# A hybrid decoder step on one core: the key pages of the paged attention move behind the input projection's tiles

## The chip, the cores and the metric

One core of one Trainium2 chip runs the whole kernel in one launch. The metric is the device time of one execution in microseconds (us). TensorE (PE) multiplies, VectorE (DVE) and ScalarE (ACT) work on vectors, GpSimd (POOL) issues the gathers by index, and SyncE (SP) issues nearly all other DMA transfers, in program order. All data are float32.

## The reference, cut to what matters

One layer runs for 256 prompt tokens and for 8 requests of 4 tokens each that share the weights. `a = RMSNorm(x)`, then one combined projection `a @ w_in` gives, for gated linear attention (GLA), q, k, v and an output gate, and for MoBA (block-sparse attention with 8 heads of 128) q, k and v. The part that the change touches is MoBA of the requests, each with 2048 past tokens in 16 pages of 128 tokens:

```
means = page_sums(cache_k)[page_table] ... / 256      # one mean key per block of two pages
idx   = top_k(q . means, 3)                           # three blocks of 8 per query and head
s     = q . k * scale - slope * distance              # selected blocks and own tokens
out   = softmax(s) @ v
```

After it come the GLA recurrence, prompt attention, an output projection with residual, PEER (16384 experts, 8 heads, top 16: rows of u and v are gathered for every token and expert), a gate per layer embedding `h += sigmoid(h @ w_ple_gate) * (p @ w_ple_proj)` and a last RMSNorm. The kernel also returns the new keys, values and GLA states.

## The kernel before, in words

Every engine has its own instruction list, and semaphores join them. Features lie on partitions, the 288 tokens (256 + 32) on the free axis.

**Projection.** The 48 column tiles of `w_in` (1 MB each, 128 x 2048 float32) are done in two halves. First come the 24 MoBA tiles, in the order v, q, k, over four slots of `wring` (`tiles`, L789; the first four at L801 with raw inputs), ACT copying each result out of its PSUM bank. The 24 GLA tiles are done later, three to each request, each cut in two halves of eight matmuls (`gla_tile`, L888), all through PSUM bank 3.

**Paged attention.** After the MoBA tiles the eight requests are worked through one by one. For each, 16 key pages (512 KB each) come through `kring`, a ring of two halves of four pages, and `pages_scores` (L841) makes the scores of one group of four pages in PSUM bank 0. SP loads the next group into a half when `k_free` says that the group in it is used up. 16 value pages come in pairs through four places of `vring` (`values`, L904; L909 adds the own tokens). The selection runs through DVE and PE in turns: block sums (`block_sums`, L853), top 3 on DVE (L1319 to L1329), mask back (`masks_back`, L859), row maxima (L865), the maximum back (L870), exponentials on ACT (L582), transposes (`turn`, L876 to L880). `own_heads` (L917) turns the result. `request` sets the order on PE: halves of GLA tiles stand between these steps, and so do the key groups of the *next* request, so that DVE's steps have time. SP's order is `request_loads`: value pairs, key groups and GLA weights mixed, one queue.

**End of attention.** The GLA values are transposed (`turn_values(0)`, L825), ACT copies them (L549), and then come the SiLU (L595) and the exponentials of the GLA decays (L598) that open the next stage.

**Tail.** After the gathers of the prompt rows, 16 tiles of the embedding gate (`gate_tile`, L1207) are done, and the last 32 units of PEER's sample rows (`sample_rows`, L1198) stand between them by `ROWS_AFTER`. Each unit needs a gathered 1 MB of `v` rows, in a ring of five that POOL refills when a unit is used, and a small diagonal that ACT makes (L712) from a coefficient of DVE (L1553), which needs a GELU on ACT (L674), which needs dot products with gathered `u` rows on DVE (L1560). After the last unit comes the last product for the sample tokens (L1241).

```
            with pe.Fori(1, NMO // SLOTS) as i:
                tiles(i, 0, aT)
...
            for g in range(NG):
                pages_scores(0, g)
            pages_scores(1, 0)
            block_sums(0)
            request(0, heads=False)
            with pe.Fori(1, DB - 2) as b:
                request(b)
```

Of the kernel before, what the change touches and what calls it, by code (L numbers as in the profile page):

```python
# [37 lines left out]
QG, KG, RG, VG, VM, QM, KM = 0, 4, 8, 16, 24, 32, 40  # L38
# [13 lines left out]
ROWS_AFTER = (0, 0, 0, 0, 0, 0, 0, 0, 3, 3, 3, 3, 3, 3, 3, 3)  # L52
# [33 lines left out]
def program(nc, A, O):  # L86
    ctx = ExitStack()
    with ctx:
# [3 lines left out]
        def sem(name):  # L92
# [30 lines left out]
        vring = ([wring[:, SLOTS - 1, j * 1024:(j + 1) * 1024] for j in range(2)] + [states[:, j, :] for j in (1, 2)] +  # L123
                 [vnat[:, t, 0:1024] for t in range(3)] + [subk[:, :, :].rearrange("p h k -> p (h k)")])
# [14 lines left out]
        kflat = big[:, NIN * N + 3 * D:NIN * N + 3 * D + 8 * 1024]  # L139
        gstate = [kflat[:, i * 1024:(i + 1) * 1024] for i in range(2)]  # L140
# [8 lines left out]
        sbias, sprob, sprobT, so = (late[:, a:b] for a, b in ((0, 512), (512, 1024), (1024, 1536), (1536, 2560)))  # L149
# [9 lines left out]
        psum8 = st[:, 704:712]  # L159

# [92 lines left out]
        def sems(text):  # L253
# [25 lines left out]
        v_in = [sem(f"v_in{i}") for i in range(4)]  # L279
        k_free, v_free = sems("k_free v_free")  # L280
        qp_done, qk_done, sc_out, sx_done, rden_done, pT_mm, pT_out, pv_done, so_out, sot_mm, sot_out = sems(
            "qp_done qk_done sc_out sx_done rden_done pT_mm pT_out pv_done so_out sot_mm sot_out")
        psum_in, bsum_mm, sel_in, sel_mm, max_in, max_mm, top_in, top_mm, den_mm = sems(
            "psum_in bsum_mm sel_in sel_mm max_in max_mm top_in top_mm den_mm")
# [20 lines left out]
        NG = NPG // 4  # L305
        W_OUT, W_PQ = NMO // SLOTS, (NMO + NOUT) // SLOTS
# [19 lines left out]
        def _(sp):  # L326
# [18 lines left out]
            def k_pages(b, *groups):  # L345
                for g in groups:
                    sp.wait_ge(k_free, b * NG + g + 1)
                    for pg in range(4):
                        page = sp.value_load(pages[0:1, bass.ds(b * NPG + g * 4 + pg, 1)], min_val=0, max_val=n_pages - 1)
                        sp.dma_start(kring[:, (g % 2) * 4 + pg, :, :].rearrange("p h k -> p (h k)"),  # L350
                                     A["kT"][bass.ds(page, 1), :, :].rearrange("a p c -> p (a c)")).then_inc(k_in[g % 2], 16)

            def v_pages(b, *pairs):
                for g in pairs:
                    sp.wait_ge(v_free, b * 2 * NG + g + 1)
                    for pg in range(2):
                        page = sp.value_load(pages[0:1, bass.ds(b * NPG + g * 2 + pg, 1)], min_val=0, max_val=n_pages - 1)  # L357
                        sp.dma_start(vring[(g % 4) * 2 + pg],
                                     A["v"][bass.ds(page, 1), :, :].rearrange("a p c -> p (a c)")).then_inc(v_in[g % 4], 16)
# [6 lines left out]
            with sp.Fori(1, NMO // SLOTS) as i:  # L366
                for k in range(SLOTS):
                    sp.wait_ge(w_slots_free, i * SLOTS + k + 1)
                    sp.dma_start(wring[:, k, 0:WT], A["w_in"][bass.ds(i * SLOTS + k + NIN - NMO, 1), :, :]
                                 .rearrange("a p w -> p (a w)")).then_inc(w_in[k], 16)  # L370
            sp.wait_ge(const_in, 16 * NCONST)
            k_pages(0, 0, 1)

            sp.wait_ge(sums_done, 1)
            for dst, src in ((sbias, "sbias"), (sown, "sown"), (rows, "rows"), (torows, "torows"), (alike, "alike")):
                sp.dma_start(dst, A[src]).then_inc(attn_in, 16)
            for j in range(GT3):
                sp.wait_ge(w_slots_free, NMO + j + 1)
                gla_weights(0, j)
            sp.wait_ge(w_slots_free, NMO + SLOTS)  # L380
            k_pages(0, 2, 3)
# [5 lines left out]
            k_pages(1, 0, 1, 2)  # L387

            def request_loads(b, following=True, second=True):

                v_pages(b, 0)
                v_pages(b, 1)
                if following:
                    k_pages(b + 1, 3)
                    gla_weights(b + 1, 0)
                v_pages(b, 2)
                v_pages(b, 3)
                if second:
                    k_pages(b + 2, 0)
                    k_pages(b + 2, 1)  # L400
                if following:
                    gla_weights(b + 1, 1)
                v_pages(b, 4)
                v_pages(b, 5)
                if second:
                    k_pages(b + 2, 2)
                v_pages(b, 6)
                v_pages(b, 7)
                if following:
                    gla_weights(b + 1, 2)  # L410

            with sp.Fori(0, DB - 2) as b:
                request_loads(b)
            request_loads(DB - 2, second=False)
            request_loads(DB - 1, following=False, second=False)
# [113 lines left out]
        def _(act):  # L529
# [14 lines left out]
            def values_out(q0):  # L544
                for t, (lo, n) in enumerate(TT):
                    for q in range(2):
                        m = 6 * (q0 == 0) + 2 * t + q
                        act.wait_ge(vt_done, m + 1)
                        act.activation(vnat[0:n, t, (q0 + q) * 512:(q0 + q + 1) * 512], ps[0:n, m % 4, :], ACT.Copy).then_inc(vt_out, 1)  # L549
# [23 lines left out]
            values_out(2)  # L573
# [5 lines left out]
            with act.Fori(0, DB) as b:  # L579
                gla_out(b, 0)  # L580
                act.wait_ge(sc_out, b + 1)
                act.activation(sprob, sprob, ACT.Exp, bias=small[:, 16:17], accum_out=small[:, 17:18]).then_inc(sx_done, 1)  # L582
                act.activation(sownp, sownp, ACT.Exp, bias=small[0:TS, 16:17], accum_out=small[0:TS, 19:20]).then_inc(sx_done, 1)
                gla_out(b, 1)
# [3 lines left out]
                gla_out(b, 2)  # L588
# [5 lines left out]
            values_out(0)  # L594
# [176 lines left out]
        def _(pe):  # L771
            for s_, n in ((w_slots_free, SLOTS), (banks_free, SLOTS), (k_free, 2), (v_free, 4), (sot_out, 1),
                          (gproj_free, GT3), (gbank_free, 1)):
                pe.sem_inc(s_, n)
# [39 lines left out]
            with pe.Fori(1, NMO // SLOTS) as i:  # L814
                tiles(i, 0, aT)

            def turn_values(q0):

                for t, (lo, n) in enumerate(TT):
                    for q in range(2):  # L820
                        m = 6 * (q0 == 0) + 2 * t + q
                        if m >= 4:
                            pe.wait_ge(vt_out, m - 3)
                        for f in range(4):
                            mm = pe.transpose(ps[0:n, m % 4, f * P:(f + 1) * P], proj[:, VG + 4 * (q0 + q) + f, lo:lo + n], ident[:, :])  # L825
                        mm.then_inc(vt_done, 1)

            pe.wait_ge(banks_free, SLOTS + NMO)
            turn_values(2)
            pe.wait_ge(vt_out, 6)  # L830

            def pages_scores(b, g):
                if g == 0:
                    pe.wait_ge(qp_done, b + 1)
                pe.wait_ge(k_in[g % 2], (b * 2 + g // 2 + 1) * 64)
                for h in range(MH):
                    for j in range(4):  # L840
                        mm = pe.matmul(ps[j * TS:(j + 1) * TS, 0, g * PAGE:(g + 1) * PAGE], qpad[:, h * TS:(h + 1) * TS],  # L841
                                       kring[:, (g % 2) * 4 + j, h, :], start=(h == 0), stop=(h == MH - 1), tile_position=(0, j * TS))
                mm.then_inc(k_free, 1)
                if g == NG - 1:
                    for h in range(MH):
                        mm = pe.matmul(ps[0:TS, 1, 0:TS], qpad[:, h * TS:(h + 1) * TS], proj[:, KM + h, T:N], start=(h == 0), stop=(h == MH - 1))
                    mm.then_inc(qk_done, 1)

            def block_sums(b):

                pe.wait_ge(psum_in, b + 1)
                for a in range(2):
                    mm = pe.matmul(ps[0:TS, 2, a:NBLK:2], rowpair[a], psum8[:, 0:NG], start=True, stop=True)  # L853
# [18 lines left out]
            def turn(b):  # L872
                pe.wait_ge(sx_done, 2 * b + 2)
                then_plain(pe)
                for g in range(NG):
                    pe.transpose(ps[:, 4, g * P:(g + 1) * P], sprob[:, g * PAGE:(g + 1) * PAGE], ident[:, :])  # L876
# [16 lines left out]
            def values(b, early):  # L893
                pe.wait_ge(pT_out, 2 * b + 2)
# [871 lines left out]
```

## Time and profile before

| | us |
|---|---|
| median of 3 runs (lowest to highest) | 2556.48 (2553.47 to 2558.43) |
| the profiled execution, its own time | 2551.35 |
| its span, first to last instruction | 2549.7 |
| PE busy, DVE, POOL, ACT busy | 2089.0, 1139.9, 798.9, 380.2 |
| mean granted TensorE clock | 0.946 of full |

The profile's page shows the shares of the span; the stages differ much, so they are read one by one. On the time axis of the profiled execution: norm and first four tiles up to 50, the other MoBA tiles 50 to 205, paged attention with the GLA tiles 205 to 700, GLA and prompt attention 700 to 840, output projection and queries to 1063, gathers of the experts' rows to 2335, the tail to 2550. A granted clock of 1.00 is 2.4 GHz, and half of it is 1.2 GHz; a mean between them is a mix in time.

### The profile page before, as it was taken

How to read it: one execution, taken by the hardware profiler on the slowest of the kernel's cores; microseconds unless marked ns; L12 is line 12 of the kernel's file. 1: busy time of each engine (PE TensorE's matmuls, PEld its weight loads, DVE VectorE, ACT ScalarE, POOL GpSimd, SP SyncE). 2: the span in 40 equal slices, each digit the busy share in tenths (PEclk: the TensorE clock that was granted, in tenths of full speed). 3: DMA queues.
4: the chain of work that ended last, by engine and by line, in shares of the span. 5: the costliest groups of instructions: out<-in, count | busy, mean ns of one | idle time of the engine just before them, and what ended most of it. 6: DMA issues, size and time to landing. Idle time of an engine off the chain costs nothing.

```text
span 2549.7 us, 28024 instructions
## 1 busy us (share of the span) xinstructions
PE 2089.0 (82%) x9920; PEld 1208.3 (47%) x9920; DVE 1139.9 (45%) x2224; ACT 380.2 (15%) x781; POOL 798.9 (31%) x598
## 2 busy tenths in 40 slices
PE   8997899989888999777777777777777777789796
PEld 6775566555567777423222222223223332236664
DVE  4000000110066315876766767664755655434702
ACT  2000001000153001211111111111111111111211
POOL 0000000000000002655555556454644554444421
PEclk9998899998866999999999999999999999999897
DMA  5357899987511335999999999999999999999997
GB/s 203 132 190 278 343 356 361 365 343 281 220 72 67 136 132 202 420 422 421 421 421 421 421 421 421 422 420 410 412 421 421 421 421 421 420 386 389 422 361 280
DMA packets 141209, 860.49 MB, mean 337 GB/s; under 512 B 16465, under 2 KB 17170, under 8 KB 54962
## 3 DMA queue, kind: packets, MB, share of 16 engines
q0 software_dynamic: 85248, 612.41, 58.3%
q1 hardware_dynamic: 55282, 244.40, 25.0%
q10 hardware_dynamic: 576, 2.36, 0.2%
q8 instruction: 58, 0.95, 0.2%
q14 instruction: 45, 0.37, 0.0%
HBM read 849.67 MB, written 9.44 MB: 337 GB/s over the span
## 4 chain that ended last, share of the span: by engine, by line
DMA 38%; PE 37%; issue 6%; DVE 6%; POOL 5%; ACT 4%; SPq 3%; POOLq 0%; ACTq 0%; DVEq 0%
DMA aT<-in_vt,big 16%; DMA wring<-in_vt,big 10%; PE ps L789 10%; PE ps L1182 8%; PE ps L888 6%; DMA big<-in_vt,big 6%; POOL big L499 4%; DVE big L1560 2%; DMA big<-in_u,big 2%; PE ps L841 2%; PE ps L904 2%; PE ps L1207 2%; PE ps L1063 1%; DMA subk<-in_v 1%; SPq L357 1%
## 5 line engine op out<-in xcount | busy, mean ns | idle before, releaser
L1560 DVE CUSTOM_DVE_ANT_0 big<-big 128x2048 f32<-128x2048 f32 x288 | 660.2, 2292 | 227.4 <-DMA big<-in_u,big 196.6
L499 POOL DMA_INDIRECT big<-in_u,big x288 | 436.4, 1515 | 402.4 <-DVE big L1542 174.7
L1182 PE MATMUL ps<-wring 128*128 128x512 f32 x816 | 381.3, 612 | 120.8 <-DMA wring<-in_vt,big 120.8
L1182 PE MATMUL ps<-aT,wring 128*128 128x512 f32 x816 | 376.1, 604 | 120.4 <-DMA aT<-in_vt,big 120.4
L1182 PEld LDWEIGHTS ps<-wring 128*128 128x128 f32 x816 | 150.3, 193 | 348.2 <-issue 202.4
L1182 PEld LDWEIGHTS ps<-aT,wring 128*128 128x128 f32 x816 | 148.4, 191 | 344.2 <-issue 188.4
L1182 PE MATMUL ps<-big,wring 128*128 128x512 f32 x416 | 194.3, 610 | 71.4 <-DMA big<-in_vt,big 71.4
L712 ACT ACTIVATE wring<-ident,big 128x128 f32<-128x128 f32 x256 | 101.8, 400 | 938.7 <-PE ps L1182 938.7
L469 POOL DMA_DIRECT2D big<-in_s x8 | 4.5, 570 | 715.5 <-PE ps L917 695.1
L507 POOL DMA_INDIRECT aT<-in_vt,big x114 | 146.1, 1282 | 193.5 <-PE ps L1182 148.6
L888 PE MATMUL ps<-aT,wring 128*128 128x288 f32 x768 | 202.2, 418 | 1.4 <-ACT big L577 1.4
L507 POOL DMA_INDIRECT wring<-in_vt,big x116 | 130.6, 1126 | 210.4 <-PE ps L1182 144.5
L888 PEld LDWEIGHTS ps<-aT,wring 128*128 128x128 f32 x768 | 144.3, 193 | 54.6 <-issue 17.8
L1182 PEld LDWEIGHTS ps<-big,wring 128*128 128x128 f32 x416 | 76.5, 193 | 187.4 <-issue 108.6
L789 PE MATMUL ps<-aT,wring 128*128 128x288 f32 x640 | 155.4, 406 | 0.0
L789 PEld LDWEIGHTS ps<-aT,wring 128*128 128x128 f32 x640 | 121.6, 190 | 33.6
L507 POOL DMA_INDIRECT big<-in_vt,big x58 | 76.4, 1318 | 91.8 <-PE ps L1182 72.6
L1547 DVE RECIPROCAL states<-states 128x1 f32<-128x1 f32 x24 | 3.9, 164 | 224.3 <-ACT big L668 224.3
L1332 DVE TENSOR_TENSOR xT<-xT,ps 128x512 f32<-128x512 f32 x8 | 5.5, 687 | 207.6 <-PE ps L859 207.6
L789 PE MATMUL ps<-big,wring 128*128 128x288 f32 x384 | 93.3, 406 | 0.0
L841 PE MATMUL ps<-big,states 128*32 128x128 f32 x2048 | 68.5, 290 | 23.0 <-DMA big<-in_kT 22.1
L789 PEld LDWEIGHTS ps<-big,wring 128*128 128x128 f32 x384 | 73.0, 190 | 20.2
(313 smaller groups left out, 2105.6 us busy)
## 6 DMA issues: line engine op xcount, KB each, us to landing
big<-in_kT SPq DMA_DIRECT2D x128, 512.0 KB, 6.1
wring<-in_w_in SPq DMA_DIRECT2D x48, 1024.0 KB, 5.7
big<-in_v SPq DMA_DIRECT2D x48, 512.0 KB, 6.6
wring<-in_v SPq DMA_DIRECT2D x32, 512.0 KB, 5.5
states<-in_v SPq DMA_DIRECT2D x32, 512.0 KB, 5.6
wring<-in_w_out SPq DMA_DIRECT2D x16, 1024.0 KB, 4.8
big<-in_w_ple SPq DMA_DIRECT2D x9, 1024.0 KB, 15.9
subk<-in_v SPq DMA_DIRECT2D x16, 512.0 KB, 7.0
```

The costliest lines, as they stand in the source:

```text
L357: page = sp.value_load(pages[0:1, bass.ds(b * NPG + g * 2 + pg, 1)], min_val=0, max_val=n_pages - 1)
L499: pool.indirect_dma_start(uring[j % UR], None, A["u"], bass.IndirectOffsetOnAxis(ap=eidx[:, j:j + 1], axis=0)).then_inc(u_in[j % UR], 16)
L507: pool.indirect_dma_start(vring2[j % VR], None, A["vt"], bass.IndirectOffsetOnAxis(ap=eidx[:, j:j + 1], axis=0)).then_inc(vt_in[j % VR], 16)
L712: act.activation(diag[:, j % 4, 0:n], token[:, :], ACT.Copy, scale=coef[:, j:j + 1]).then_inc(diag_set, 1)
L789: mm = pe.matmul(ps[:, k, 0:N], wring[:, k, kt * P:(kt + 1) * P], rhs[:, kt, :], start=(kt == 0), stop=(kt == KT - 1))
L841: mm = pe.matmul(ps[j * TS:(j + 1) * TS, 0, g * PAGE:(g + 1) * PAGE], qpad[:, h * TS:(h + 1) * TS], kring[:, (g % 2) * 4 + j, h, :], start ...
L888: mm = pe.matmul(ps[:, 3, 0:N], wring[:, j, kt * P:(kt + 1) * P], aT[:, kt, :], start=(kt == 0), stop=(kt == KT - 1))
L904: mm = pe.matmul(ps[j * TS:(j + 1) * TS, 6 + c, :], sprobT[:, (g // 2) * P + j * TS:(g // 2) * P + (j + 1) * TS], vring[2 * (g % 4) + pg][ ...
L1063: mm = pe.matmul(ps[:, k, 0:N], wring[:, k, kt * P:(kt + 1) * P], proj[:, OT + kt, :], start=(kt == 8), stop=(kt == 7))
L1182: mm = pe.matmul(ps[:, 4 * t + c, :], diag[:, j % 4, :], vring2[j % VR][:, c * 512:(c + 1) * 512], start=(j % P == 0), stop=(j % P == P - ...
L1207: mm = pe.matmul(ps[:, 4 + j % 4, 0:T], homes[j][:, kt * P:(kt + 1) * P], xT[:, kt, 0:T], start=(kt == 0), stop=(kt == KT - 1))
L1560: dve.tensor_tensor_reduce(prod, uring[j % UR], cnat[:, tile_of(j), :], 1.0, 0.0, ALU.mult, ALU.add, hid[:, j:j + 1]).then_inc(u_read, 1)
```

## The change

The MoBA columns are now in the order q, k, v. From the third turn of MoBA tiles on (16 tiles), PE does one whole tile and then two groups of four key pages, so that all 32 groups of the eight requests are scored during the projection. DVE brings each request's scaled and biased scores from PSUM (banks 4 and 5 in turn) into `kept[b]`, eight buffers of 512 columns, and the page sums into `psums`. In the attention stage only the own tokens are scored, and the four value groups (now four pages each, in the space that the key ring had) of one request stand between the selection steps of the *next* one. The loops over the requests are unrolled. The GLA values are transposed among the last value groups. In the tail `ROWS_AFTER` gives rows to tiles 10 to 15 only, 28 in all instead of 24, and one GELU and one coefficient step stand two tiles and one tile later.

```diff
-QG, KG, RG, VG, VM, QM, KM = 0, 4, 8, 16, 24, 32, 40
+QG, KG, RG, VG, QM, KM, VM = 0, 4, 8, 16, 24, 32, 40
-ROWS_AFTER = (0, 0, 0, 0, 0, 0, 0, 0, 3, 3, 3, 3, 3, 3, 3, 3)
+ROWS_AFTER = (0, 0, 0, 0, 0, 0, 0, 0, 0, 0, 3, 5, 5, 5, 5, 5)
...
@@ SP
+            for k in range(SLOTS):
+                moba_weights(1, k)
+            sp.wait_ge(const_in, 16 * NCONST)
+            sp.wait_ge(z_done, 1)
+            k_pages(0, 0)
+            k_pages(1, 1)
+            for k in range(SLOTS):
+                moba_weights(2, k)
...
+            with sp.Fori(2, NMO // SLOTS - 1) as i:
+                for k in range(SLOTS):
+                    for c in range(2):
+                        if c:
+                            moba_weights(i + 1, k)
+                        sp.wait_ge(k_free, i * 8 + (2 * k + c - 15))
+                        k_pages(i * 8 + (2 * k + c - 14), c)
...
+            for b in range(DB):
+                v_pages(4 * b + 2)
+                if b + 2 < DB:
+                    gla_weights(b + 2, 0)
+                v_pages(4 * b + 3)
...
-            sp.wait_ge(v_free, DB * 2 * NG + 4)
+            sp.wait_ge(pT_mm, DB)
...
@@ ACT
+            for b in range(DB):
+                gla_out(b, 0)
+                gla_out(b, 1)
+                probabilities(b)
+                if b:
+                    attended_out(b - 1)
+                probabilities_out(b)
+                gla_out(b, 2)
+            for m in range(6, 10):
+                value_out(m)
+            attended_out(DB - 1)
...
-                if j in (0, 3, 6):
+                if j in (0, 3, 8):
                     gelu(2 * heads + 1 + j // 3)
...
@@ PE
+            with pe.Fori(2, NMO // SLOTS) as i:
+                for k in range(SLOTS):
+                    for half in range(2):
+                        half_tile(i, k, half)
+                    for half in range(2):
+                        pages_scores(i * 2 + (k // 2 - 4), 2 * (k % 2) + half, 4 + k // 2)
...
+            for b in range(-1, DB - 1):
+                nxt = b + 1
+                gla_tile(nxt, 0, 0)
+                own_scores(nxt)
+                block_sums(nxt)
+                if b >= 0:
+                    values(b, 0)
+                gla_tile(nxt, 0, 1)
+                masks_back(nxt)
+                if b >= 0:
+                    values(b, 1)
+                gla_tile(nxt, 1, 0)
+                row_maxima(nxt)
+                if b >= 0:
+                    values(b, 2)
+                gla_tile(nxt, 1, 1)
+                maximum_back(nxt)
+                if b >= 0:
+                    values(b, 3)
+                gla_tile(nxt, 2, 0)
+                turn(nxt)
+                if b >= 0:
+                    own_heads(b)
+                gla_tile(nxt, 2, 1)
+            values(DB - 1, 0)
+            values(DB - 1, 1)
...
+            turn_value(6)
+            turn_value(7)
+            values(DB - 1, 2)
...
+            values(DB - 1, 3)
...
@@ DVE
+            def keep_scores(b):
+                dve.wait_ge(k_free, (b + 1) * NG)
+                bank = ps[:, 4 + b % 2, :]
+                dve.tensor_reduce(psums[:, b * NG:(b + 1) * NG], bank.rearrange("q (g k) -> q g k", k=PAGE), AX.X, ALU.add)
+                dve.scalar_tensor_tensor(out=kept[b], in0=bank, scalar=SCALE, in1=sbias, op0=ALU.mult, op1=ALU.add).then_inc(kept_in, 1)
...
             gated(6)
+            gated(7)
             coefficients(2 * heads + 3)
```

## Rows read from the trace of the kernel before

**Rows 1.** Busy time by window: us, engines' busy us (instructions), clock, DMA share, GB/s

```profile
80.00:128.00 48.00, 48.00 (x199) 37.62 (x198) 0.00 (x0) 2.46 (x6) 0.00 (x0) 1.00 0.37 131
...
255.00:265.00 10.00, 5.33 (x48) 4.09 (x50) 0.35 (x2) 0.00 (x0) 0.00 (x0) 0.87 1.03 415
...
418.00:475.00 57.00, 52.60 (x482) 33.08 (x481) 5.34 (x21) 5.77 (x13) 0.00 (x0) 0.94 0.92 351
```

**Rows 2.** The chain that ended last, first part: start us, us, what

```profile
50.33 155.21 PE ps L789 x640
```

**Rows 3.** The same chain, one request of the paged attention

```profile
416.94 1.83 PE ps L909 x4
418.77 4.08 PE ps L888 x16
422.85 1.89 PE ps L841 x64
...
428.81 0.53 PE ps L859 x4
...
438.24 1.88 PE ps L917 x16
...
444.98 0.31 PE ps L880 x2
...
449.36 1.86 PE ps L904 x16
...
474.75 4.08 PE ps L888 x16
```

**Rows 4.** Timeline of PE: start, us, line, output<-inputs [idle before <-what ended it]

```profile
263.81 3.64 PE L841 MATMUL ps<-big,states 128*32 128x128 f32 x64 [4.67 <-DMA big<-in_kT]
...
458.28 2.77 PE L904 MATMUL ps<-wring,xT 128*32 128x512 f32 x6 [3.52 <-DMA wring<-in_v]
```

**Rows 5.** Timeline of SP's queue: eight key pages issued

```profile
226.21 10.17 SPq L350 DMA_DIRECT2D big<-in_kT  x8
```

**Rows 6.** Source line L350, the key pages: from issue to landing

```profile
DMA to landing us min/median/max: 3.4/6.1/9.9
```

**Rows 7.** Timeline of DVE: first and last step of the top-3 selection

```profile
454.89 0.15 DVE L1319 COPY states<-ps 32x8 f32<-32x8 f32 x1 [7.25 <-PE ps L853]
...
456.70 0.16 DVE L1329 TENSOR_SCALAR states<-states 32x8 f32<-32x8 f32 x1
```

**Rows 8.** Timeline of PE, the end of the last request

```profile
689.18 1.90 PE L909 MATMUL ps<-big,xT 32*32 32x512 f32 x4
```

**Rows 9.** Timeline of ACT, the end of the attention stage

```profile
705.99 1.16 ACT L598 ACTIVATE big<-big 128x1152 f32<-128x1152 f32 x1
```

**Rows 10.** Timeline of PE in the tail

```profile
2400.59 9.77 PE L1207 MATMUL ps<-xT,big 128*128 128x256 f32 x32 [5.80 <-DMA big<-in_w_ple]
2415.92 1.94 PE L1198 MATMUL ps<-wring 128*32 128x512 f32 x8 [5.56 <-ACT wring L712]
...
2425.87 1.94 PE L1198 MATMUL ps<-aT,wring 128*32 128x512 f32 x8 [3.04 <-DMA aT<-in_vt,big]
2427.73 8.16 PE L1207 MATMUL ps<-xT,big 128*128 128x256 f32 x32
```

**Rows 11.** Timeline of ACT in the tail: the GELU moved by the change

```profile
2413.16 0.21 ACT L674 ACTIVATE big<-big 128x8 f32<-128x8 f32 x1 [7.45 <-DVE big L1560]
```

**Rows 12.** The chain that ended last, its last part

```profile
2448.87 7.11 PE ps L1207 x32
2455.97 2.71 PE ps L1198 x24
...
2497.07 5.57 DMA wring<-in_vt,big
...
2504.68 15.21 DMA wring<-in_vt,big
...
2520.02 1.97 PE ps L1198 x8
```

More of the change, by code:

```diff
@@ L343, in weights, with k_pages, v_pages @@
                                  .rearrange("a p w -> p (a w)")).then_inc(w_in[k], 16)
[L345 to L359, printed above, removed]
+            def k_pages(group, ring):
+                for pg in range(4):
+                    page = sp.value_load(pages[0:1, bass.ds(group * 4 + pg, 1)], min_val=0, max_val=n_pages - 1)
+                    sp.dma_start(kring[:, ring * 4 + pg, :, :].rearrange("p h k -> p (h k)"),
+                                 A["kT"][bass.ds(page, 1), :, :].rearrange("a p c -> p (a c)")).then_inc(k_in[ring], 16)
+            def v_pages(group):
+                if group < 2:
+                    sp.wait_ge(k_free, DB * NG - 1 + group)
+                else:
+                    sp.wait_ge(v_free, group - 1)
+                for pg in range(4):
+                    page = sp.value_load(pages[0:1, group * 4 + pg:group * 4 + pg + 1], min_val=0, max_val=n_pages - 1)
+                    sp.dma_start(vpage[(group % 2) * 4 + pg],
+                                 A["v"][bass.ds(page, 1), :, :].rearrange("a p c -> p (a c)")).then_inc(v_in[group % 2], 16)
             def gla_weights(b, j):
@@ L571, in _ @@
                 copy_out(i, 0, proj[:, NIN - NMO:NIN, :])
-            values_out(2)
+            for m in range(6):
+                value_out(m)
             def gla_out(b, j):
@@ L840, in pages_scores, with half_tile @@
                     for j in range(4):
[L841 removed]
+                        mm = pe.matmul(ps[j * TS:(j + 1) * TS, bank, g * PAGE:(g + 1) * PAGE], qpad[:, h * TS:(h + 1) * TS],
                                        kring[:, (g % 2) * 4 + j, h, :], start=(h == 0), stop=(h == MH - 1), tile_position=(0, j * TS))
                 mm.then_inc(k_free, 1)
[L844 to L847, printed above, removed]
+            def half_tile(i, k, half):
+                if not half:
+                    pe.wait_ge(w_in[k], (i + 1) * 16)
+                    pe.wait_ge(banks_free, i * SLOTS + k + 1)
+                for kt in range(KT // 2 * half, KT // 2 * (1 + half)):
+                    mm = pe.matmul(ps[:, k, 0:N], wring[:, k, kt * P:(kt + 1) * P], aT[:, kt, :], start=(kt == 0), stop=(kt == KT - 1))
+                if half:
+                    mm.then_inc(w_slots_free, 1)
@@ L849, in block_sums, with own_scores @@
+            pe.wait_ge(banks_free, SLOTS + NMO)
+            for m in range(6):
+                turn_value(m)
+            pe.wait_ge(vt_out, 6)
+            def own_scores(b):
+                pe.wait_ge(qp_done, DB + b + 1)
+                for h in range(MH):
+                    mm = pe.matmul(ps[0:TS, 0, 0:TS], qpad[:, h * TS:(h + 1) * TS], proj[:, KM + h, T:N], start=(h == 0), stop=(h == MH - 1))
+                mm.then_inc(own_mm, 1)
             def block_sums(b):
-                pe.wait_ge(psum_in, b + 1)
+                pe.wait_ge(kept_in, b + 3)
+                if b:
+                    pe.wait_ge(rden_done, b)
@@ L1345, in heads_out @@
                                 ps[:, 1, TS:2 * TS].rearrange("p (h t) -> p h t", t=TQ)).then_inc(sot_out, 1)
+            dve.wait_ge(banks_free, 3 * SLOTS)
             queries(0)
             dve.wait_ge(attn_in, 80)
-            softmax(0, before=False)
-            with dve.Fori(1, DB - 1) as b:
-                own.enter(b - 1, 11)
+            for b in range(DB):
+                keep_scores(b)
+                queries((b + 1) % DB)
+            for b in range(DB):
                 softmax(b)
-                heads_out(b - 1)
-                own.leave(DB - 2)
-            softmax(DB - 1, after=False)
-            heads_out(DB - 2)
+                if b:
+                    heads_out(b - 1)
             heads_out(DB - 1)
```

235 lines of the change are left out of this document (95 added, 140 removed).

## The prediction, made before the changed kernel ran

> **What bounds the kernel now.** I read the busy time by window first. In the projection PE is busy the whole time at full clock while the transfers run at 131 GB/s and the DMA engines are 0.37 used. In the attention stage it is the other way: 351 GB/s at a share of 0.92, with PE at a clock of 0.94; where the share is full, the same kind of traffic makes 415 GB/s [rows 1]. So one stage has free DMA time, the next has too little of it. The chain of waits gives the sizes. The 20 MoBA tiles take 155.21 us, 7.76 each [rows 2]. One request takes 474.75 - 418.77 = 55.98 us, in which PE has real work for some 46: six GLA halves of 4.08, four key groups of 1.89, four value groups of 1.86, 1.83 for L909, 1.88 for L917, and eight small steps from 0.53 to 0.31 (2.85 together), of which the first and the last stand there [rows 3]. The other 10 us are waits for value pages and what follows them: after a wait of 3.52 us, six matmul records take 2.77 us where a whole value group of 16 took 1.86 [rows 3, 4]. The tail is a chain of its own (below).
>
> **The change, step by step.**
>
> *Projection with keys.* A tile now brings 1.05 MB of weights and eight pages of 0.52 MB: 5.24 MB. Three prices for one tile and its two groups: PE alone 7.76 + 2 x 1.89 = 11.5 us; the transfers alone 5.24 MB / 415 GB/s = 12.6 us; SP's issuing of eight pages 10.2 us [rows 5]. None of the three hides the others fully, because the ring is short. Call the end of a tile's first group 0. SP then issues the first half's pages, weights, the second half's pages: 10.2 us, and the last lands 6.1 later (median, [rows 6]), at 16.3. Then come the second group (1.9), a tile (7.8) and that tile's first group (1.9): 27.8 us for two tiles, 13.9 for one. At the rate of the old attention stage, 351 GB/s, it would be 14.9. I take 14.3, between the two; the ends are 12.6 (transfers never idle) and 16.4 (each tile's second group waits, and what follows runs at half clock as after the waits above; I take 5 us of it, an estimate, in which 2.5 us of work are lost: 13.9 + 2.5). Four tiles without keys, up to 50.33 + 31.0 = 81.4; the first with keys 11.5 (its pages are loaded); 15 x 14.3 = 214.5. End at 307.4 instead of 205.5. So 102 us are added here.
>
> Behind the waiting page groups in PE's order stands the next tile, and in SP's queue, behind the wait for a used half, the weights of the turn after; they are four tiles ahead, so they are not late. DVE's part per request, reduction, scaling and the next queries, has a whole tile of 7.76 us as cover; if it were late, the first group of every second tile would wait. ACT copies each tile's bank out under the next page groups. The reordered columns, `kept` in place of one buffer, and the unrolled loops I cost at nothing: they issue no more work on PE.
>
> *Attention.* The turning of the MoBA values stays as it is, 4.3 us up to the first page group. The first pass has no values: 6 x 4.08 + 2.85 + 0.3 for the block sums = 27.6 us. Seven passes have four value groups (7.4), L909 and L917 (3.7) besides: 38.7, and a new wait: the next pass's first tile uses bank 3 right behind the last tile of this one, so it waits for ACT's copy, which stood under other work before. The trace has no such wait by itself; between 0 and some 2 us I take 0.8. 39.5 x 7 = 276.5. The transfers of a pass are 16 pages and 3 tiles, 11.5 MB, 27.8 us at 415 GB/s, which PE's 39 cover. A value half is refilled while a group, two GLA halves and a small step run, about 10 us; four pages take 5.1 to issue and 3.4 to 6.1 to land [rows 5, 6], so a wait of 0 to 1.2 us each, which I leave at 0 (end: 2.4 a pass, 17 in all). The selection on DVE takes 2.0 us from first to last step [rows 7]; a value group and a GLA half, 5.9 us, cover it, and likewise each later step.
>
> The last request's groups 2 and 3 are asked for only when its groups 0 and 1 are done: 1.86 + 10.2 + 6.1 + 1.86 = 20.0 us to the end of the last group. Sum: 307.4 + 4.3 + 27.6 + 276.5 + 20.0 = 635.8 for the start of L909, which is at 689.18 before [rows 8]: 53.4 us gained. From there to the decay exponentials on ACT there are 16.8 us now [rows 8, 9], in which PE turns the GLA values and ACT copies them after `own_heads`. With that done earlier it is L909, two scaled copies, `own_heads`, the small DVE steps and a table load, an estimate of 11: 5.5 more (0 to 8). What follows (GLA, output projection, gathers) has the same work and only starts earlier.
>
> *Tail.* ACT's GELU at 2413.16 waits 7.45 us for the last dot product, and it stands ahead of the diagonals in ACT's order [rows 11]. So PE, done with tile 8 at 2410.4, stands 5.56 us, and the three units that follow are paid for one by one until the next tile at 2427.73 [rows 10]: 17.3 us for 2.71 us of work [rows 12]. With rows only from tile 10 on, tiles 9 and 10 fill this time, and the units' rows have landed: 14.6 us gained, less what the weights of tiles 9 and 10 are late (0 to 4; their transfers share the full DMA with the gathers). Later, five units stand behind each tile where three did. Five gathers of 1.05 MB need 12.6 us at 415 GB/s, tile and units 7.1 + 4.5 = 11.6, and the ring lets a gather start only when its place is used, so I add 1.5 us to each of five such batches: -7.5. At the end, eight units with waits of 5.57 and 15.21 us for their gathers, from 2497 to 2522, become four: their gathers start in the batch before, so some 15 us instead of 25: +10. Together 17 us (10 to 24).
>
> **Sum.** 53.4 + 5.5 + 17 = 76 us. The profiled execution of 2551.35 would become 2475. The median of the runs, 2556.48, lies 5.1 above that execution, so I forecast 2480.
>
> **Rivals.**
>
> *A. Transfers never idle.* The 415 GB/s window speaks for it, 13.9 by the ring against. 12.6 a tile gives 25 more, no wait for bank 3 6 more, the tail's 24 another 7: 2480 - 38 = 2442.
>
> *B. The clock falls in every tile.* PE now waits some 2 to 4 us for pages once a tile or every second one. After a wait of 4.67 us a key group took 3.64 us instead of 1.89, which is the half clock [rows 3, 4]. For it: these waits recur. Against: they get shorter when PE gets slower. 16.4 a tile costs 15 x 2.1 = 32 more; with slow value halves (17, of which half) and 10 less in the tail, near 2517.
>
> The Trainium skill, page "TensorE: Matmul & The Clock Gate", section "HAM oscillation", tells of a loop in which a DMA wait ahead of every burst makes each burst start at the low clock. By that rule the case is B; the two waits above agree with it, and no row shows such waits in every tile.
>
> *C. Slower: the two halves of the ring fall into one.* SP has one queue. If the reload of the first half starts in effect only when both groups are used, as where a late second half delays the next first one each time, a tile is 11.5 of PE work plus 16.3 of issue and landing, less the 7.76 of the tile that hides it: 20.1. That is 15 x 5.8 = 87 us, and 2480 + 87 = 2567. It decides from 14.3 + 76 / 15 = 19.4 a tile, or 270 GB/s. Against it: the two halves have separate waits, and under the same ring the old stage kept 351 GB/s [rows 1].
>
> *D. The DMA time saved is needed anyway.* If the two refills late in a pass each waited 3.52 us, as one does now [rows 4], seven passes would give back 49: 2529, still faster. Against: the passes ask for 11.5 MB, not 19.9.
>
> **How the numbers follow.** The forecast has 0.62, its own range 2460 to 2500; A 0.16, B 0.13, C 0.04, D 0.05. The range 2442 to 2517 takes in A and B and leaves out C and D. A measurement can tell about 0.2% (5 us) from no change. Faster by more than that are the forecast, A, B and D, 0.96, less 0.03 for unknown costs that add up: 0.02 of it to no change, 0.01 beyond. So faster 0.93, same 0.02, slower 0.04 + 0.01 = 0.05.
>
> **What would show it.** Projection from 81 to some 307 us, with a DMA share over 0.9 and about 14 us between the starts of tiles; key pages as what PE waits for, ahead of the second group of a tile more than of the first. Passes of 39 to 40 us with PE nearly without gaps, a short wait for ACT at each pass's start. L909 of the last request near 636, the decay exponentials near 647. In the tail no PE wait between tiles 8 and 10, and the last unit some 75 us, of which 17 from the tail, earlier. The prediction is wrong if a tile takes over 17 us, if a pass takes over 45, or if the gain before 700 is given back later on the way to the gathers.

## The result, and the profile after

The changed kernel takes 2523.65 us (median of 4 runs, 2520.82 to 2524.38); the kernel before, beside it, 2557.45. The ratio is 0.9864, its 95% interval 0.9843 to 0.9885: faster by 30 to 40 us. The forecast was 2480 with a range of 2442 to 2517: the sign was right, the gain is less than half of what was forecast, and the time lies outside the range. The profiled execution's span fell from 2549.7 to 2522.8, by 26.9 where 76 was forecast.

The rows were read against the steps of the sum. First, busy time by window (columns as in [rows 1]), after, in the projection with keys, the seven passes and the end of the attention:

```profile
112.00:145.00 33.00, 25.34 (x321) 20.05 (x320) 1.44 (x4) 0.82 (x2) 0.00 (x0) 0.90 0.87 333
145.00:176.00 31.00, 25.11 (x321) 19.97 (x320) 1.08 (x3) 0.82 (x2) 0.00 (x0) 0.89 0.87 323
...
365.00:655.75 290.75, 281.26 (x1561) 177.75 (x1561) 29.16 (x132) 29.53 (x76) 0.00 (x0) 0.96 0.74 280
655.75:684.00 28.25, 17.31 (x116) 8.10 (x116) 3.88 (x14) 9.81 (x13) 1.39 (x2) 0.83 0.84 328
```

Each of the first two holds about two tiles. Beside [rows 1] PE is no longer busy all the time (25 of 31 us), its clock is 0.89, and the transfers stand at 323 to 333 GB/s, not at the 415 of a full stretch. Neither PE nor the DMA engines are full, so something alternates between them. The chain of waits, after, shows it (start us, us, what):

```profile
131.88 9.07 DMA big<-in_kT
141.00 3.64 PE ps L845 x64
144.63 8.27 PE ps L854 x32
152.90 1.93 PE ps L845 x64
...
164.58 7.71 DMA big<-in_kT
172.33 3.64 PE ps L845 x64
```

L845 is a group of key pages, L854 a tile. From 141.00 to 172.33 it is one turn of the ring: 31.3 us for two tiles. Between 154.85 and 164.58 the chain runs through SP's issuing of eight pages (9.7). Then the last page takes 7.71 to land, and the group behind it takes 3.64 where the next one takes 1.93. Landing of all key pages, after:

```profile
DMA to landing us min/median/max: 3.4/5.8/9.1
```

The median is close to the 6.1 of [rows 6]. The chain does not hang on the median page but on the last one of the burst: its eight such pieces lie between 7.41 and 9.07. The same stretch by windows, to see the clock:

```profile
134.30:141.00 6.70, 0.01 (x1) 0.01 (x1) 0.00 (x0) 0.00 (x0) 0.00 (x0) 0.81 1.03 416
141.00:144.64 3.64, 3.64 (x65) 3.03 (x65) 0.00 (x0) 0.00 (x0) 0.00 (x0) 0.50 1.05 421
144.64:152.60 7.96, 7.96 (x32) 6.14 (x32) 1.38 (x3) 0.00 (x0) 0.00 (x0) 0.96 0.95 326
```

PE waits 6.7 us, then works a whole group at 0.50 (1.2 of 2.4 GHz) and gets full speed back in the tile.

In the passes, the timeline of PE, after, around the step to the next request (start, us, line, names and shapes, count, [idle before <- what ended it]). L928 is a GLA half, L942 a value group, L948 the own tokens' values, L916 the first small step of the turn, L956 `own_heads`:

```profile
390.97 3.60 PE L942 MATMUL ps<-big,xT 128*32 128x512 f32 x16 [2.00 <-DMA big<-in_v]
394.50 1.90 PE L948 MATMUL ps<-big,xT 32*32 32x512 f32 x4
396.33 4.15 PE L928 MATMUL ps<-aT,wring 128*128 128x288 f32 x16
400.31 0.60 PE L916 MATMUL ps<-ident,big 128*128 128x128 f32 x4
...
401.59 1.95 PE L956 MATMUL ps<-fold,xT 128*128 128x4 f32 x16
403.40 5.82 PE L928 MATMUL ps<-aT,wring 128*128 128x288 f32 x16
```

and by windows:

```profile
400.48:403.40 2.92, 2.92 (x26) 2.68 (x24) 0.17 (x1) 0.67 (x2) 0.00 (x0) 1.00 0.75 293
403.40:409.22 5.82, 5.82 (x18) 3.93 (x17) 0.19 (x1) 0.00 (x0) 0.00 (x0) 0.71 0.00 1
```

The GLA half at 403.40 waits for nothing: PE was busy for the 2.9 us ahead of it, with the small steps of the turn and the sixteen products four columns wide of `own_heads` (L956). Yet it takes 5.82 us at a clock of 0.71 where others take 4.15. Five of the seven passes have such a half (four of 5.82, one of 7.15). Waits for value pages do not tell which: two of the five (at 483.11 and 650.01) stand in passes without such a wait, and a pass with a wait of 1.28 has its half at 4.13. The value group at 390.97, behind a wait of 2.00, ran slowly as well, 3.60 instead of 1.92.

The end of attention, PE and then ACT, after, which answer to [rows 8] and [rows 9]:

```profile
667.81 3.42 PE L942 MATMUL ps<-big,xT 128*32 128x512 f32 x16 [7.39 <-DMA big<-in_v]
...
674.78 1.90 PE L948 MATMUL ps<-big,xT 32*32 32x512 f32 x4
```

```profile
683.67 1.16 ACT L620 ACTIVATE big<-big 128x1152 f32<-128x1152 f32 x1
```

The last own-token values start at 674.78 instead of 689.18, the decay exponentials at 683.67 instead of 705.99: 22.3 us earlier. From there to the first gate tile nothing changes (1633.3 us in both). The tail, after, PE, answering to [rows 10] (L1239 is a gate tile, L1230 a unit):

```profile
2316.96 7.17 PE L1239 MATMUL ps<-xT,wring 128*128 128x256 f32 x32 [2.57 <-DVE xT L1611]
...
2378.19 24.02 PE L1239 MATMUL ps<-xT,big 128*128 128x256 f32 x96 [5.71 <-DMA big<-in_w_ple]
2402.14 1.92 PE L1230 MATMUL ps<-wring 128*32 128x512 f32 x16
...
2412.24 1.06 PE L1230 MATMUL ps<-aT,wring 128*32 128x512 f32 x8
...
2422.37 7.17 PE L1239 MATMUL ps<-xT,big 128*128 128x256 f32 x32
...
2483.06 1.94 PE L1230 MATMUL ps<-big,wring 128*32 128x512 f32 x8 [2.32 <-DMA big<-in_vt,big]
2488.00 1.94 PE L1230 MATMUL ps<-wring 128*32 128x512 f32 x8 [3.00 <-DMA wring<-in_vt,big]
2492.97 1.94 PE L1230 MATMUL ps<-wring 128*32 128x512 f32 x8 [3.03 <-DMA wring<-in_vt,big]
```

and SP's queue beside the last units, where L465 loads gate weights a second time:

```profile
2476.69 4.42 SPq L465 DMA_DIRECT2D aT<-in_w_ple  x2
...
2489.99 5.29 SPq L465 DMA_DIRECT2D wring<-in_w_ple  x2
```

Tiles 8 to 10 now run without a gap (24.02 us). The first batch of five units takes 10.1 us, and the last units come 5 us apart at half the matmul speed, while the second loads of gate weights are under way. From first gate tile to last unit it is 176.0 us, before 180.8: 4.8 gained.

### The profile page after: what moved, and what is told of

Its sections match the earlier page's. It is cut to its first block, busy times and chain, and to the rows that moved or that the text cites. A ratio compares the mean times of both kernels' runs of the same rounds, so it can differ in the third digit from the quotient of the medians.

```text
span 2522.8 us, 27583 instructions
## 1 busy us (share of the span) xinstructions
PE 2067.6 (82%) x9920; PEld 1205.0 (48%) x9920; DVE 1141.7 (45%) x2232; ACT 371.0 (15%) x774; POOL 808.6 (32%) x598
## 3 DMA queue, kind: packets, MB, share of 16 engines
q8 instruction: 62, 1.02, 0.2%
## 4 chain that ended last, share of the span: by engine, by line
DMA 40%; PE 36%; issue 6%; DVE 6%; POOL 5%; ACT 4%; SPq 3%; POOLq 0%; ACTq 0%; DVEq 0%
DMA aT<-in_vt,big 17%; DMA wring<-in_vt,big 9%; PE ps L1214 8%; DMA big<-in_vt,big 7%; PE ps L928 7%; PE ps L811 5%; POOL big L508 4%; DMA big<-in_kT 3%; PE ps L854 3%; DVE big L1597 2%; PE ps L942 2%; PE ps L845 2%; DMA big<-in_u,big 2%; PE ps L1239 2%; DMA big<-in_v 1%
## 5 line engine op out<-in xcount | busy, mean ns | idle before, releaser
L1214 PEld LDWEIGHTS ps<-aT,wring 128*128 128x128 f32 x816 | 148.4, 191 | 345.0 <-issue 195.4
L928 PE MATMUL ps<-aT,wring 128*128 128x288 f32 x768 | 208.5, 427 | 5.4 <-ACT big L586 4.4
L928 PEld LDWEIGHTS ps<-aT,wring 128*128 128x128 f32 x768 | 148.1, 198 | 71.3 <-issue 30.9
L1214 PEld LDWEIGHTS ps<-big,wring 128*128 128x128 f32 x416 | 77.1, 194 | 186.4 <-issue 109.1
L854 PE MATMUL ps<-aT,wring 128*128 128x288 f32 x512 | 129.7, 412 | 0.0
L845 PE MATMUL ps<-big,states 128*32 128x128 f32 x2048 | 74.2, 308 | 49.7 <-DMA big<-in_kT 49.5
L1341 DVE TENSOR_REDUCE states<-ps 128x4 f32<-128x512 f32 x8 | 5.5, 692 | 241.3 <-PE ps L845 241.3
L854 PEld LDWEIGHTS ps<-aT,wring 128*128 128x128 f32 x512 | 97.0, 192 | 29.5 <-issue 3.7
L845 PEld LDWEIGHTS ps<-big,states 128*32 128x32 f32 x2048 | 63.8, 125 | 61.3 <-DMA big<-in_kT 56.0
```

Source lines behind the costliest of these rows:

```text
L845: mm = pe.matmul(ps[j * TS:(j + 1) * TS, bank, g * PAGE:(g + 1) * PAGE], qpad[:, h * TS:(h + 1) * TS], kring[:, (g % 2) * 4 + j, h, :], st ...
L854: mm = pe.matmul(ps[:, k, 0:N], wring[:, k, kt * P:(kt + 1) * P], aT[:, kt, :], start=(kt == 0), stop=(kt == KT - 1))
L928: mm = pe.matmul(ps[:, 3, 0:N], wring[:, j, kt * P:(kt + 1) * P], aT[:, kt, :], start=(kt == 0), stop=(kt == KT - 1))
L1214: mm = pe.matmul(ps[:, 4 * t + c, :], diag[:, j % 4, :], vring2[j % VR][:, c * 512:(c + 1) * 512], start=(j % P == 0), stop=(j % P == P - ...
L1341: dve.tensor_reduce(psums[:, b * NG:(b + 1) * NG], bank.rearrange("q (g k) -> q g k", k=PAGE), AX.X, ALU.add)
```

## The experiments

Two questions were put: what sets the 15.7 us of a tile, and where do the passes and the tail lose? For the first, M names the turn of the ring (a half comes free, SP issues, the last page lands, PE's groups and tile follow) and T the rate of the transfers. For the passes N names the small matmuls. For the tail S says that the gathers set its pace. The start of the turning of the V tiles, right behind the last key group, measures the projection by itself:

| kernel | V turn starts | span | median | ratio to before, 95% |
|---|---|---|---|---|
| after | 332.43 | 2522.8 | 2523.65 | 0.9864 (0.9843 to 0.9885) |
| e1_half_order | 288.43 | 2476.7 | 2479.40 | 0.9681 (0.9655 to 0.9707) |
| e2_weights_last | 300.93 | 2491.9 | 2504.42 | 0.9792 (0.9774 to 0.9810) |
| e3_half_pages | 300.71 | 2487.5 | 2489.09 (one run) | |
| e4_slow_issue | 350.66 | 2541.1 | 2542.75 (one run) | |

**One group behind each half tile** (e1_half_order).

```diff
                     for half in range(2):
                         half_tile(i, k, half)
-                    for half in range(2):
                         pages_scores(i * 2 + (k // 2 - 4), 2 * (k % 2) + half, 4 + k // 2)
```

> One key group behind each half tile instead of two behind the whole tile; everything else as in the changed kernel. Theory M (the ring loop: in the changed kernel two tiles make one loop of SP's issuing of eight pages and a weight tile 10.1 us, landing of the last page 7.7, a group at half clock 3.6, a tile 8.1, a group 1.9: 31.4, measured 31.2, or 15.7 a tile): each half of the ring now has a reload of its own, 4 pages issued 4.7 + landing about 7 + its group 1.9 = 13.6 to 14.3 a tile, with waits of 2 to 3 us ahead of both groups; 20 to 30 us faster, 2495 to 2503. Theory T (the transfers' rate, 5.24 MB at the 335 GB/s of that stage, is the bound): 15.7 a tile as now, 2523. Theory K (the half clock after waits decides): two waits a tile instead of one in two tiles, about 16 a tile, 2528.

A tile takes 12.7 us, 44 us are gained in the projection, and 46 in the span. PE's timeline and one window:

```profile
146.33 1.95 PE L845 MATMUL ps<-big,states 128*32 128x128 f32 x64 [0.69 <-DMA big<-in_kT]
...
152.29 1.95 PE L845 MATMUL ps<-big,states 128*32 128x128 f32 x64
...
159.04 1.95 PE L845 MATMUL ps<-big,states 128*32 128x128 f32 x64 [0.71 <-DMA big<-in_kT]
```

```profile
145.00:176.00 31.00, 28.91 (x397) 22.37 (x396) 1.38 (x3) 1.23 (x3) 0.00 (x0) 1.00 1.02 410
```

and the chain, in which only SP's issuing of four pages (4.2) stands between a group and the landing:

```profile
146.33 2.00 PE ps L845 x64
...
152.68 6.31 DMA big<-in_kT
159.04 2.00 PE ps L845 x64
```

The same bytes, tiles and groups, in another order: so it was neither the bytes nor the work on PE. Where 4.15 us of matmuls stand between two groups, the halves of the ring come free apart from each other and one is always being loaded: the DMA share is 1.02 (full), waits are 0.7, and the clock is 1.00. M has the direction and the loop; the gain goes beyond its number, because each of its terms came out shorter: 2.0 for the group, 4.2 of issue (4.7 expected) and 6.3 of landing (7 expected), 12.7 with the short steps between. But 12.7 is also what 410 GB/s makes of 5.24 MB, so the turn of the ring and the rate of the transfers now cost the same, and no run here shows which of the two would hold a further change back.

**The weight tile behind the second half's pages** (e2_weights_last).

```diff
                     for c in range(2):
-                        if c:
-                            moba_weights(i + 1, k)
                         sp.wait_ge(k_free, i * 8 + (2 * k + c - 15))
                         k_pages(i * 8 + (2 * k + c - 14), c)
+                    moba_weights(i + 1, k)
```

> SP issues the next turn's weight tile after the second half of the ring instead of between the halves. M: the weight tile leaves the loop, 0.4 us of issue and about 2.5 us of transfer ahead of the last page: 2.9 us less in two tiles, 14.2 a tile, 22 us faster, about 2502. T: the same bytes, 15.7 a tile, 2523. K: the waits get shorter, but a group behind one still runs at half clock: as M or a little less.

The median is the one that M gives; the profiled execution was the shortest, 11 under it. In it:

```profile
146.48 1.96 PE L844 MATMUL ps<-big,states 128*32 128x128 f32 x64 [1.90 <-DMA big<-in_kT]
...
159.46 1.95 PE L844 MATMUL ps<-big,states 128*32 128x128 f32 x64 [1.18 <-DMA big<-in_kT]
```

With 1 MB less ahead of the last page the chain's last landings here are 6.5 and 6.1, the waits 1.2 to 2.3, and the groups behind them run at full speed; of all groups of the projection two still took 3.4. The gain per two tiles is 31.5 / 8 = 3.9 us, about the weights' transfer (1.05 MB at 415 GB/s, 2.5) and the half-clock excess of one group (1.7). This holds for the profiled execution: by the ratios the order is worth some 18 us to the changed kernel, and not its 31.

**Half of each page** (e3_half_pages).

```diff
-                    sp.dma_start(kring[:, ring * 4 + pg, :, :].rearrange("p h k -> p (h k)"),
-                                 A["kT"][bass.ds(page, 1), :, :].rearrange("a p c -> p (a c)")).then_inc(k_in[ring], 16)
+                    sp.dma_start(kring[:, ring * 4 + pg, :, :].rearrange("p h k -> p (h k)")[:, 0:w],
+                                 A["kT"][bass.ds(page, 1), :, 0:w].rearrange("a p c -> p (a c)")).then_inc(k_in[ring], 16)
```

> Of every key page after the first two groups only half the columns are brought (256 KB instead of 512 KB); the other half of the scores then uses old columns. The number of transfers and SP's work stay. M: issue stays 10.1, landing falls to some 4.5, the second group waits less: 26.4 to 28 for two tiles, 13.2 to 14.0 a tile, 27 to 38 us faster. T: 3.15 MB a tile at 335 GB/s is 9.4 us, so PE's 11.5 decides: 63 us faster.

In the edit `w` is 512 of 1024 columns for every group but the first two.

```profile
145.00:176.00 31.00, 28.69 (x445) 23.14 (x447) 1.38 (x3) 1.23 (x3) 0.00 (x0) 1.00 0.59 206
```

With half the bytes a tile still takes some 13 us, at a DMA share of 0.59: issue, landing (median 3.3) and PE's part remain. The 31.7 us gained are M's; T's 63 are missed.

**SP takes longer to issue** (e4_slow_issue).

```diff
                     page = sp.value_load(pages[0:1, bass.ds(group * 4 + pg, 1)], min_val=0, max_val=n_pages - 1)
+                    page = sp.value_load(pages[0:1, bass.ds(group * 4 + pg, 1)], min_val=0, max_val=n_pages - 1)
```

> SP reads each key page's number twice before it issues the transfer, about 0.45 us more for each of the 128 pages; the same bytes. M: 8 x 0.45 = 3.6 us more in the loop of two tiles, 17.5 a tile, 27 us slower, about 2551. T: SP's 14 us a tile are still below 15.7, so the same, 2523.

18.2 us are lost in the projection and 18.3 in the span, by pages that bring not one byte more. M had 27, by 3.6 us more issue in a turn. In the chain the issue of a turn takes 14.2 instead of 9.7, so 4.5 were added, but the pieces in which the chain waits for the last page became shorter (5.97 and 5.54 instead of 9.07 and 7.71), as if the transfers had used the longer issue to catch up. So issue time is on the path, and about half of what is added to it arrives (18.2 of 8 x 4.5). This kernel and the one of half pages ran once each, so their sizes rest on the shift of the V turn in the trace.

**The tail alone** (e5_tail_only), on the kernel before; DVE and ACT follow the same order as in the change.

```diff
-ROWS_AFTER = (0, 0, 0, 0, 0, 0, 0, 0, 3, 3, 3, 3, 3, 3, 3, 3)
+ROWS_AFTER = (0, 0, 0, 0, 0, 0, 0, 0, 0, 0, 3, 5, 5, 5, 5, 5)
```

> The kernel before with the change's tail alone (rows behind tiles 10 to 15, the GELU behind tile 8, the coefficient step one tile later). Theory S (the tail's gain is its own, and as the trace of the changed kernel reads it: 22.3 us earlier at the first gate tile, 27.05 at the last unit, so 4.8): 4 to 6 us faster, 2553. The working of the forecast: 17 us faster, 2541. Theory 0 (the gain is only there because the stages before moved): no change.

2548.71 against 2555.0, ratio 0.9966 (0.9948 to 0.9984): 4 to 13 us, not 17.

**`own_heads` behind the last GLA half** (e6_heads_later, on e1_half_order; e9_heads_alone, on the changed kernel itself).

```diff
                 turn(nxt)
+                gla_tile(nxt, 2, 1)
                 if b >= 0:
                     own_heads(b)
-                gla_tile(nxt, 2, 1)
```

> On e1_half_order: own_heads of the request stands behind the last GLA half of the pass instead of ahead of it, so that the long stretch of narrow matmuls (transposes, sums, own_heads, about 3 us) is cut in two and ACT's copy of bank 3 lies under own_heads. Theory N (the low clock in a pass follows the stretch of narrow matmuls: the half behind own_heads took 5.7 us or more instead of 4.1 in 5 of 7 passes): 5 x 1.7 + 7 x 0.6 = 12.7 us faster than e1, 2467. Theory W (the low clock follows waits for value pages): only the wait for ACT goes, 4 us, 2475.

> The kernel after, with own_heads behind the pass's last GLA half instead of before it, and nothing else; the projection order stays as in the change. Theory N (the low clock of that GLA half comes from the narrow matmuls ahead of it, whatever the projection did): in the kernel after five of seven such halves take 5.8 to 7.2 us instead of 4.1, so 10 us at least go; with what the pair of e1_half_order and e6_heads_later showed (spans 2476.7 and 2454.5) up to 22. Median some 2501 to 2514 where the kernel after has 2523.65. Rival (the slow halves come from the value pages being late, and e6_heads_later was faster only because its projection had left the transfers in another place): within 5 of 2523.65, halves of 5.8 us still there.

e6_heads_later: 2458.23, ratio 0.9654 (0.9608 to 0.9700). By the ratios it can't be told from e1_half_order, whose interval overlaps this one, but the traces can be laid side by side. The span is 22.2 under that of e1_half_order. Of that, 13.6 are there at the decay exponentials (637.39 and 623.83), which is N's number. Most of the rest, 8.1, comes between them and the first gate tile, where the two kernels have the same program. Twenty us of that stretch, at the same distance behind the exponentials, first e1_half_order, then e6_heads_later:

```profile
746.09:766.09 20.00, 19.11 (x72) 16.40 (x73) 4.48 (x16) 2.92 (x5) 0.64 (x2) 0.50 0.07 27
732.54:752.54 20.00, 18.13 (x105) 14.87 (x105) 9.54 (x23) 6.78 (x11) 0.10 (x1) 0.99 0.07 27
```

PE works through the same list of small matmuls at a clock of 0.50 in the one and 0.99 in the other. The other three kernels with the move of `own_heads` do not have this gain, so it is not a part of what the move is worth; why the clock differs there stays open.

e9_heads_alone: 2507.95, ratio 0.9812 (0.9780 to 0.9844), 16 under the changed kernel by the medians and 13 by the ratios, within N's numbers. PE in e9_heads_alone, at the place of the second timeline above:

```profile
395.44 4.15 PE L928 MATMUL ps<-aT,wring 128*128 128x288 f32 x16
...
400.71 4.15 PE L928 MATMUL ps<-aT,wring 128*128 128x288 f32 x16
404.69 1.84 PE L956 MATMUL ps<-fold,xT 128*128 128x4 f32 x16
406.39 4.13 PE L928 MATMUL ps<-aT,wring 128*128 128x288 f32 x16
```

No GLA half of the passes takes more than 4.2 us in either of the two. In the kept traces it holds for all: the six with `own_heads` ahead of the half (the changed kernel, e1 to e4, e7) have four to six slow halves in seven passes each, the four with the half ahead of it (e6, e8, e9, e10) none. Waits for value pages are still there (1.60 and 0.97 among them in e9_heads_alone), so these are not what made the halves slow. The wait of 0.59 for ACT at a pass's start is gone in six of seven places as well, since `own_heads` now stands in front of it: 3.5 us of the gain.

**Second gate-weight loads only after all units** (e7_again_late, on e1_half_order; e8_both adds the move of `own_heads`).

```diff
             for p in range(TRANSIENT):
-                sp.wait_ge(pe_units, NU - VR + p + 1)
+                sp.wait_ge(pe_units, NU)
```

> On e1_half_order: the five tiles of gate weights that are brought a second time at the very end are issued only when all units are done, instead of one behind each of the last units. Theory A (each of the last four units stands 5 us behind the one before it because its gather shares the DMA engines with one of these loads): units 2.5 us apart, the last one 6 to 7 us earlier; the last product then waits for the loads up to 3 us, so 3 to 6 us faster than e1, 2475. Rival G (the gathers alone set the 5 us): the last unit where it was, and the loads late, 5 us slower, 2484.

> e6 and e7 together on e1. They lie in stages apart from each other: the sum of both, 2461 by N and A, 2480 by W and G.

The last three units of e7_again_late come 2.5 us apart (waits of 0.56 and 0.52) where those of e1_half_order come 5 apart: the second loads did take half of the transfers from the gathers. But then the last product waits for these loads, in the chain of e7_again_late:

```profile
2437.10 1.97 PE ps L1229 x8
...
2441.15 15.70 DMA wring<-in_w_ple
...
2456.90 9.48 PE ps L1272 x256
```

2476.36 (0.9703, 0.9664 to 0.9741) is no different from e1_half_order, and e8_both with 2464.45 (0.9663, 0.9629 to 0.9696) is not better than e6_heads_later. The bytes have to come before the end in either order. From the first gate tile to the last unit e7_again_late takes 171.7 us where e1_half_order takes 176.0, from there to the end of the span 37.2 where that takes 29.2: in the tail it loses 3.6. So A has the spacing of the units, but not the gain.

The traces also show why e8_both is 7.4 behind e6_heads_later in the span. At the decay exponentials it is 5.1 ahead; from there to the first gate tile it takes 8.5 more, in the stretch told above, and from the first gate tile to the end 4.0 more.

**The old tail with the fast attention** (e10_old_tail: e6_heads_later with three units behind each gate tile from tile 8 on).

```diff
-ROWS_AFTER = (0, 0, 0, 0, 0, 0, 0, 0, 0, 0, 3, 5, 5, 5, 5, 5)
+ROWS_AFTER = (0, 0, 0, 0, 0, 0, 0, 0, 3, 3, 3, 3, 3, 3, 3, 3)
```

> e6_heads_later with the tail of the kernel before (three units of rows behind each gate tile from tile 8 on, and the GELU where it stood). Theory S (the tail change is worth a few us, since the gathers and not the gate tiles set the end): e5_tail_only was 8.7 below before and the kernel after gained 4.8 from the first gate tile to the last unit, so this is 4 to 9 slower than e6_heads_later: 2462 to 2467 where that has 2458.23. The forecast's size of the step: 17 slower, 2475.

2469.06, ratio 0.9658 (0.9637 to 0.9680). By the medians that is 11 slower than e6_heads_later, by the ratios it can't be told from it. The traces bound it better: from first gate tile to last unit 183.5 us against 175.5, 8.0. With 4.8 in the changed kernel and 6.4 in e5_tail_only (180.8 to 174.4) the step is worth 5 to 8 us up to the last unit. Up to the end of the span the same three pairs give 4.6, 6.1 and 10.7. Either way it is not the 17 of the forecast.

## Why the prediction was wrong

The sum gave 76 us; the span lost 26.9. Point by point, predicted and measured in the profiled execution:

| step | predicted | measured | short by |
|---|---|---|---|
| end of projection with keys | 307.4 | 332.4 | 25.0 |
| V turn and first pass | 31.9 | 32.6 | 0.7 |
| seven passes | 276.5 | 290.7 | 14.2 |
| last groups, to the own-token values | 20.0 | 19.0 | -1.0 |
| own-token values to decay exponentials | 11 | 8.9 | -2.1 |
| tail, gain | 17 | 4.8 | 12.2 |

**Projection: the mechanism was right, a term was mis-sized.** The step "SP issues the first half's pages, weights, the second half's pages: 10.2 us, and the last lands 6.1 later" has the loop as the chain shows it, and e2 to e4 move it by each of its members. What failed is the 6.1: that is the median page's landing, and the turn waits for the last page of a full burst, with the weights ahead of it: 7.4 to 9.1. The other part is the group behind the wait, 3.64 instead of 1.89, which the prediction had put in the upper end only, though its own rows [rows 3, 4] showed it after a wait of 4.67. 10.2 + 8 + 3.6 + 8 + 1.9 = 31.7 for two tiles, against 27.8 worked out and 31 to 33 measured. Taking 14.3 instead of 13.9 was no cover for that.

Rival B was nearer: 16.4 a tile against 15.7. The low clock recurs, but in every second tile only. The Trainium skill's page "TensorE: Matmul & The Clock Gate", section "HAM oscillation", tells of a loop in which the DMA wait ahead of every burst makes each burst start at the low clock. The trace agrees behind the waits of 5.8 and 6.7 us; groups behind waits of 0.47 and 0.50 took 1.96, at full speed. B's sum is wrong as it is written: 32, half of 17 and 10 added to 2480 make 2530, not the 2517 at which the range ends. That 2523.65 lies between the two is in part luck: the 32 of the tiles came to 25, slow value groups in the passes to 1.7, and the slow GLA halves were not in B at all. Rival A's 12.6 a tile is reached by e1_half_order alone, with 12.7. Rival C did not come: the two halves stay apart. D came in part, with value waits of 5.6 us in all seven passes together, not 49.

**Passes: a cause that was not on the list.** ACT's wait was 0.59 a pass (0.8 predicted). The value waits, which the sum left at 0, came to 5.6 in four places, within the 0 to 17 that was given, and one group behind them lost another 1.7 to the low clock. What was left out is the GLA half behind `own_heads`: four times 1.67 and once 3.0 over 4.15, 9.7 of the 14.2 us. The kernel before has two such halves at 5.82 in its profiled execution too, at 552.36 and 609.92, both right behind `own_heads`, and the prediction's 4.08 for all halves passed over them. e6 and e9 show the cause to be the order of PE's small steps; that two of seven halves escape it is not explained.

**Tail: two terms.** The 14.6 us at tiles 9 and 10 came: tile 11 starts at 2405.13, which with the 22.3 gained before is 2427.4 on the old time axis, where tile 9 stood [rows 10]. The five batches took 36 us instead of 30, and the last four units 18.3 instead of 15, 9 together. e7_again_late shows the reason for the latter: the second loads share the DMA with the last gathers. The other 3 are a fault of the sum, which set new terms against rows of before instead of adding up the new tail: from tile 11 on its own terms make 5 x 13.1 + 15 = 80.5, the same way took 94.2 before (2427.73 to the end of the last unit), and the difference is 13.7, not 17. The bytes of the tail did not change, and there was little room to move them faster. From the first gate tile to the last unit, before and after:

```profile
2339.27:2520.00 180.73, 152.37 (x762) 106.25 (x763) 81.41 (x117) 29.90 (x75) 70.56 (x49) 0.89 0.95 382
2316.96:2493.00 176.04, 149.44 (x766) 105.83 (x767) 81.33 (x117) 29.92 (x75) 72.18 (x49) 0.93 0.98 398
```

The DMA share was 0.95 and is 0.98: the PE time that was filled had been waiting beside transfers that were nearly full.

**From the attention to the gathers** nothing was given back, as predicted.

Left open: which of the small steps ahead of the slow GLA half lowers the clock, why it does so in some passes only, and what bounds a tile in the order of e1_half_order.

## What to carry to other kernels

Where a ring's reload is on the path, price it by the last page of the burst with all that is queued ahead of it, not by the median page, and add the half-clock work behind the wait; then look for an order that frees the halves evenly, which here was worth 44 us in the projection for one line moved. A gap filled in a stretch where the transfers are full gives only what the transfers let it. Small matmuls were not neutral here for what followed them; where a trace shows a slow wide group behind a run of them, try putting the wide work between two runs.

## What was not expected of the hardware

PE's clock fell without any wait: after 2.9 us of small matmuls, busy throughout, a GLA half ran at 0.71 (5.82 us for 4.15), and with a wide half between the small steps none did. Transfers kept 410 GB/s beside a PE at a clock of 1.00, in the order of e1_half_order. At the end, where SP's loads run beside the gathers, a unit comes every 5 us, and every 2.5 without them.
